# The first expert product in two row groups of the TensorE array, in two passes

## The edit

A product over 128 rows of contraction becomes two products over 64 rows, one for each half (row group) of the array. A panel is computed in two passes over its two slots, in two banks of PSUM instead of one. In the first pass rows 0 to 63 add to the tiles of the first bank and rows 64 to 127 to those of the second; in the second pass they exchange. The first passes of two panels stand ahead of their second passes, so that a pass is never followed at once by the one that it exchanges with; a slot is released in the second pass. Four banks (0 to 3) take the place of two. The one-hot products of an odd panel stand between the first passes of the next two panels, those of an even panel between the two second passes. The gelu reads 256 columns from each of two banks in one instruction.

```diff
+def hidden_banks(p):
+    return [2 * (p % 2), 2 * (p % 2) + 1]
...
-        job(("hidden", p), [p % 2], "act", S_U + 2 * p + 1)
+        job(("hidden", p), hidden_banks(p), "act", S_U + 2 * p + 1)
...
+        def grouped_panel(p, second):
+            for half in range(2):
+                w = slot_ready(S_U + 2 * p + half).rearrange("p (c n) -> p c n", c=4)
+                for c in range(4):
+                    for k in range(2):
+                        for group in range(2):
+                            n = 1 - group if second else group
+                            rows = slice(group * P // 2, (group + 1) * P // 2)
+                            last = mm(ps[:, hidden_banks(p)[n], k * P:(k + 1) * P], w[rows, c, (2 * n + k) * P:(2 * n + k + 1) * P],
+                                      xsT[rows, 4 * half + c, :], start=not second and half == 0 and c == 0 and k == 0,
+                                      stop=second and half == 1 and c == 3, skip_group_check=True)
+                if second:
+                    used(last)
+            if not second:
+                last.then_inc(S["partial"], 1)
...
         for p in range(PANELS):
-            wait_banks(pe, "hidden", p)
-            for half in range(2):
-                turned_product(S_U + 2 * p + half, xsT, half, p % 2, by_block)
+            if p % 2 == 0:
+                wait_banks(pe, "hidden", p)
+                grouped_panel(p, False)
+
+                one_hot_products(p - 1)
+                wait_banks(pe, "hidden", p + 1)
+                grouped_panel(p + 1, False)
+            pe.wait_ge(S["partial"], p + 1)
+            grouped_panel(p, True)
             if p == 0:
                 key_scores(3)
             if p == SEL_PANEL:
                 wait_banks(pe, "selT")
                 pe.wait_ge(S["sel_ready"], 1)
                 turned(4, [sel[:, n, :] for n in range(4)])
...
+            if p % 2 == 0:
+                one_hot_products(p)
...
-            read_out(fn(flat(hid[:, 4 * p:4 * p + 4, :]), ps[:, p % 2, :], ACT.Gelu_apprx_tanh), "hidden", p)
+            banks, tiles = hidden_banks(p), hid[:, 4 * p:4 * p + 4, :]
+            read_out(fn(tiles.rearrange("p (b a) n -> p b (a n)", b=len(banks)), ps[:, banks[0]:banks[-1] + 1, 0:HALF // len(banks)],
+                        ACT.Gelu_apprx_tanh), "hidden", p)
```

More of the change, by code:

```diff
@@ L282, in build @@
         max_ready=1, exp_ready=1, p_ready=1, lnsum_ready=1, centred=1, lnsq_ready=1, lnvar_ready=1, lnrstd_ready=1, ln_ready=1, silu_ready=1,
-        gate_ready=1, merged_ready=1, xn_ready=1, hsq_ready=1, hvar_ready=1, hrstd_ready=1, rdiag_ready=1, shifted_ready=1,
+        partial=1, gate_ready=1, merged_ready=1, xn_ready=1, hsq_ready=1, hvar_ready=1, hrstd_ready=1, rdiag_ready=1, shifted_ready=1,
         weight_exp=1, sel_ready=1, same_ready=1, hot_ready=1, weighed_ready=1,
@@ L724, in _, with one_hot_products @@
                 key_scores(n - 1)
+        def grouped_panel(p, second):
[13 more added lines that the diff above has]
+                last.then_inc(S["partial"], 1)
+        def one_hot_products(p):
+            if p <= SEL_PANEL:
+                return
+            for i in panel_g_jobs(p):
+                wait_banks(pe, "g", i)
+                pe.wait_ge(S["hot_ready"], i + 1)
+                for t in range(G_TOK):
+                    for part in range(2):
+                        last = mm(ps[:, 5 + i % 3, t * P:(t + 1) * P], hot2[:, i % 2, t, :], hot1[:, i % 2, part, t, :],
+                                  start=part == 0, stop=part == 1)
+                done(last)
         wait_read(pe, "rstd")
         for p in range(PANELS):
-            wait_banks(pe, "hidden", p)
-            for half in range(2):
-                turned_product(S_U + 2 * p + half, xsT, half, p % 2, by_block)
+            if p % 2 == 0:
[6 more added lines that the diff above has]
+            grouped_panel(p, True)
             if p == 0:
```

## What the kernel has to compute

```python
def peer_ffn(xn, w_q, sub_keys, u_tab, v_tab):
    ...
        g = jax.nn.softmax(top_s, axis=-1).astype(xb.dtype)
        u_sel = jnp.take(u_tab, idx, axis=0)
        act = jax.nn.gelu(jnp.einsum("thkd,td->thk", u_sel, xb)) * g
        v_sel = jnp.take(v_tab, idx, axis=0)
        return jnp.einsum("thk,thkd->td", act, v_sel)
```

## The kernel as it stood

| | before |
| --- | --- |
| median of 3 runs | 746.91 us |
| the profiled execution's own time | 744.97 us |
| its span, slowest core | 743.4 us |
| TensorE busy, share of the span | 99% |
| weight loads busy (they overlap the products) | 72% |
| VectorE, ScalarE busy | 37%, 20% |
| first expert product (L680 with `xsT`), instructions, busy | 2,048, 232.7 us |
| second expert product (L755), instructions, busy | 520, 219.9 us |
| one-hot products (L744), instructions, busy | 256, 16.9 us |
| granted clock of TensorE, mean of each core | 0.998 to 1.000 |

### Its profile

How to read it: one execution, slowest core, us unless ns; L and a number is a source line. 1 busy time by engine, 2 the same in 40 slices (tenths; PEclk the granted TensorE clock), 3 DMA queues, 4 the chain that set the end, 5 groups by cost and what they waited for, 6 DMA issues and landing times.

```text
span 743.4 us, 9727 instructions; the slowest of 8 cores (741.9 to 743.4 us)
## 1 busy us (share of the span) xinstructions
PE 734.5 (99%) x4129; PEld 532.9 (72%) x4129; DVE 276.0 (37%) x740; ACT 145.8 (20%) x244; POOL 20.2 (3%) x25
## 2 busy tenths in 40 slices
PE   8999999999999999999999999999999999999996
PEld 6986664666744999999999999999444444444443
DVE  2995994222011079930036556656600000000002
ACT  2146444272111321000212233223000000000000
POOL 1202300000000000000000000000000000000000
PEclk9999999999999999999999999999999999999999
DMA  8999995000598977998987777777999999999860
GB/s 248 340 339 323 333 344 168 26 1 2 175 287 295 325 255 277 291 295 295 300 289 256 258 266 261 266 247 268 302 308 301 315 297 312 309 299 315 298 216 28
DMA packets 28874, 191.98 MB, mean 258 GB/s; under 512 B 3472, under 2 KB 3744, under 8 KB 7072
## 3 DMA queue, kind: packets, MB, share of 16 engines
q1 hardware_dynamic: 28688, 191.10, 77.1%
q10 hardware_dynamic: 144, 0.26, 0.1%
HBM read 190.83 MB, written 0.52 MB: 257 GB/s over the span
## 4 chain that ended last, share of the span: by engine, by line
PE 90%; DMA 6%; SPq 2%; ACT 1%; DVE 0%; issue 0%; DVEq 0%
PE ps L680 35%; PE ps L755 30%; PE ps L431 9%; DMA xtok<-xtok 5%; PE ps L624 4%; PE ps L567 4%; SPq L345 2%; PE ps L744 2%; PE ps L498 2%; PE ps L575 1%; DMA xown<-xown 1%; PE ps L597 1%; PE ps L446 1%; PE ps L453 1%; PE ps L704 0%; PE ps L541 0%
## 5 line engine op out<-in xcount | busy, mean ns | idle before, releaser
L680 PE MATMUL ps<-xsT,ring 128*128 128x128 f32 x2048 | 232.7, 275 | 0.0
L680 PEld LDWEIGHTS ps<-xsT,ring 128*128 128x128 f32 x2048 | 230.2, 192 | 0.0
L755 PE MATMUL ps<-ring,hid 128*128 128x512 f32 (+1 forms) x520 | 219.9, 586 | 0.0
L755 PEld LDWEIGHTS ps<-ring,hid 128*128 128x128 f32 x520 | 98.7, 190 | 120.9 <-issue 120.5
L1346 DVE TENSOR_TENSOR h_own<-ps,h_own 128x512 f32<-128x512 f32 x1 | 0.7, 690 | 199.1 <-PE ps L755 199.1
L1074 DVE SCALAR_TENSOR_TENSOR conv<-u,vec,conv 128x128 f32<-128x128 f32 x240 | 66.6, 352 | 0.0
L953 ACT ACTIVATE hid<-ps 128x512 f32<-128x512 f32 x32 | 19.1, 597 | 190.7 <-PE ps L680 190.7
L1317 DVE TENSOR_TENSOR same<-iota,selT 128x512 f16<-128x512 f16 x32 | 22.0, 687 | 64.9 <-PE ps L744 46.7
L970 ACT ACTIVATE stat<-stat 128x1 f32<-128x1 f32 x1 | 0.3, 294 | 218.7 <-DVE stat L1356 218.7
L1321 DVE TENSOR_TENSOR hot<-same,selT 128x512 f16<-128x512 f16 x64 | 41.1, 683 | 0.0
L453 PE MATMUL ps<-xgain,ring 128*128 128x158 f32 x256 | 35.1, 298 | 1.4 <-DVE xgain L1047 1.1
(11 more groups left out here) (193 smaller groups left out, 483.4 us busy)
## 6 DMA issues: line engine op xcount, KB each, us to landing
ring<-utab SPq DMA_DIRECT2D x64, 1024.0 KB, 6.5
ring<-vtab SPq DMA_DIRECT2D x64, 1024.0 KB, 6.6
ring<-wfront SPq DMA_DIRECT2D x35, 1024.0 KB, 13.0
xall<-xall SPq DMA_DIRECT2D x8, 512.0 KB, 26.9
xtok<-xtok SPq DMA_DIRECT2D x8, 512.0 KB, 20.5
wkv<-wkv SPq DMA_DIRECT2D x1, 1280.0 KB, 24.6
ring<-wfront SPq DMA_DIRECT2D x2, 512.0 KB, 7.7
wq<-wq SPq DMA_DIRECT2D x1, 1024.0 KB, 27.2
```

Of the source, the lines that this page charges most:

```text
L680: last = mm(ps[:, bank, k * P:(k + 1) * P], w[:, c, k * P:(k + 1) * P], tokens[:, 4 * half + c, :], start=half == 0 and k == 0 and c == 0, ...
L755: return mm(to, hid[:, a, :], rows[:, first:end], start=start, stop=stop)
```

## Forecast, written ahead of the run

TensorE was taken to bound the stretch; no gain from the paired row groups and about 6 us for 38 mode switches took 746.9 us to 753 us, no change within 2% (chance 0.76). The range was 742 to 770 us.

## Measured

Change in run time: +0.98%.

| | before | after |
| --- | --- | --- |
| median time | 746.91 us | 754.18 us |
| ratio, 95% interval | | 1.0098, 1.0075 to 1.0121 |
| span, slowest core; mean of eight cores | 743.4; 742.7 us | 752.6; 750.7 us |
| start of the first expert product, mean of eight cores | 271.85 us | 274.40 us |
| from there to the start of the second expert product | 245.17 us | 250.54 us |

The kernel is 1% slower: 7.3 us by the medians. These are over five executions of each kernel, two of which fell in a state with a lower granted clock; the ratio uses the other three, whose medians are 746.44 and 753.91 us. The mean spans differ by 8.0 us, of which 5.4 us lie in the first expert product, 2.5 us ahead of it and 0.1 us in the second.

The account below looks back on a forecast made before the run.

Parts of the forecast that it names:

- Two row groups run side by side: First expert product's panels: loads and products of both 64-row groups overlap, as in the rotary scores, 0.43 us per 512-column pair.
- The step between instructions stays at 112 ns, so the 10 us down to the bare stream are not won: Panels: 107 ns per 128 columns would gain 10 us at most, but loads 0.11 us apart keep 112 ns; gain nothing.
- A change of form costs 0.15 to 0.2 us, 38 of them, about 6 us: Around one-hot blocks, key scores, the selection's turn, start and end: loads not pulled ahead, plus drain; all on the path.
- The ring, VectorE, ScalarE and the banks keep enough distance: Ring holds four slots through a panel pair, loads keep slack (queue waits 3.5 us each); the others keep a panel's distance.
- Nothing else moves: Whole kernel: the sum added only about 6 us for mode switches to 746.9 us, with no further term.
- The way to slower: four instructions per step are too many: Whole stage: loads or sequencer cannot sustain four per 112 ns; 124 ns a pair adds 25 us, 778 us; slower 0.19.

## Review

### Why the prediction came close, and what it missed

The kernel is 1% slower (746.91 to 754.18 us) because TensorE has to change between products over 64 and over 128 rows 38 times, at about 0.13 us each, while the grouped products themselves bring nothing. That is 4.9 of the 8.0 us between the mean spans; 2.5 us more lie in a later start of the stage, whose cause stays open, 0.5 us in cores that were held up now and then, and 0.1 us in the second expert product. The proof is in the kernel before: with only its one-hot products in two row groups, and its panels untouched, a panel and its block took 8.34 us instead of 8.09, the same as after the change, and the kernel 749.97 us where that before took 745.73 beside it. With twice the changes of form in the kernel after, that period was 8.65 us and the time 757.61 us; with the one-hot products in the same row groups as the panels it was 8.15 us wherever TensorE did not stand still. And with one row group left out of the kernel after, which keeps its 38 changes but has the old number of instructions and the old start, the time was 750.83 us. The prediction said 753 us, with 742 to 770 as its range.

- **Two row groups run side by side.** Right. It was read from the rotary scores, products of the attention branch over 64 rows that stood in the kernel already, where four 64-row weight loads fit into the time of two full ones. A panel of 128 half-deep instructions took 7.16 us against 7.15 for 64 full ones, and with one of the groups left out a panel still took as long.
- **The step between instructions stays at 112 ns, so the 10 us down to the bare stream are not won.** Right in what it gives. The prediction put it down to the spacing of weight loads. Half the instructions kept the same step, which excludes the rate of issue; whether it is each group's loads or its products was not separated.
- **A change of form costs 0.15 to 0.2 us, 38 of them, about 6 us.** The mechanism was right and the size a little too large. The entry to a one-hot block costs 0.11 us (0.89 to 1.00), the return to the panels 0.14 us (7.20 to 7.34). On the cores that were not held up otherwise the stage grew from 245.2 to 250.1 us: 4.9 us over 38 changes, 0.13 each. The estimate came from 512-column float32 products. The Trainium skill, "TensorEngine Tiling (Array Packing)", Key Properties, says that changing the tiling mode drains TensorE. The trace agrees in what it can show: at a change of form the next weight load began together with its product (both at 413.14 us), where before it began 0.11 us ahead of it, beside the last product. Whether the array was empty by then it does not show, since the ends of products are modelled.
- **The ring, VectorE, ScalarE and the banks keep enough distance.** Right. A slot landed 9.0 us after its issue instead of 6.5, which fits slots that are given back in bursts, yet TensorE waited for none in this stage.
- **Nothing else moves.** Wrong, and this is the step that failed: the sum had no term outside the stage. The first expert product began 2.5 us later (271.85 to 274.40 us, mean of the cores), in a stretch that is bound by the first loads and that the change does not touch. Of the 2.5 us, 1.8 were there at TensorE's 257th product already (42.7 to 44.5 us). It was no accident of one execution: the eight spans had means of 750.5 to 750.7 us in three executions, against 742.7 us before. With one row group left out, which brings the instruction count back to that of before, the start was back at 271.85 us. The start of a kernel with twice the changes of form and all 4,096 instructions was 273.8 us, but one with all of them and grouped one-hots as well began at 272.9. So a longer program goes with a later start by 1 to 2.5 us; through what is not shown, since as many instruction packets (three) arrived in the first 75 us on core 7 before and after.
- **The way to slower: four instructions per step are too many.** Not as it was put, for the pace held. (At 778 us it lay outside the stated range, too.) But a faint form of it showed: TensorE stood still for up to 0.46 us per core, 0.16 us in the mean, waiting for nothing that the profile names. Each of these six pieces ended 1.3 to 1.5 us after the end of an instruction packet, which points to the supply of instructions. Where the one-hot products were grouped as well, it was 1.9 us in the mean, and took about half of what 32 saved changes of form should have brought: the kernel took 754.40 us.

By the medians the forecast was 1.2 us low, by the mean spans (8.0 us longer, 6 forecast) 2 us: about 1 us too much for the changes of form, against 2.5 us missing at the start and 0.5 us in the unevenness of the cores.

### What to carry to other kernels

Two row groups pay where an operand has only 64 rows, as in the rotary scores, where a pair of products took the 0.43 us of a full one; where it has 128, splitting it in two doubles the instructions for the same time. Every change between products over 64 and over 128 rows is a small toll of about 0.13 us on the critical engine: count the changes in the program's order, and keep products of one form together. Judge such a rearrangement by its period in the chain of waits and not by TensorE's busy share, which was 99% before and 98% after.

### What the runs showed that was not expected

- The toll is the same whichever side is grouped: full panels with grouped one-hots, and grouped panels with full one-hots, both gave 7.34 and 1.00 us. In both the first weight load after the change starts with its product instead of 0.11 us ahead.
- A block of 16 float16 products costs the float32 panel behind it 0.05 us even without a change of form (7.20 instead of 7.15 us, before); two half blocks cost it twice that.
- A program with 4,096 more instructions on TensorE brings 16 KB instruction packets every 7 us or so instead of every 13, in a stage where the DMA engines are 80% to 90% busy. Only kernels with the denser stream had stretches where TensorE stood still though it waited for no other engine and no slot. In the kernel with grouped one-hots all 27 of them that the chains of waits show ended 1.1 to 1.5 us after the end of an instruction packet. The cores differed in this stage by 1.1 us in the kernel after and by 4.8 us in that with grouped one-hots, where those of the kernels with the old count agreed within 0.1 us. The kernel with twice the changes of form was nearly even too, 255.1 to 255.6 us: its stream is as long, and packets came every 7.3 us, where they came every 7.2 us after and every 6.9 us with grouped one-hots. Why so small a difference should spare it is not shown.
